# A decoder block on eight cores: the pool projection folded into the input projection's weights

**Profiler page.** One profiled execution on the slowest core, in us unless ns is written; L12 is line 12 of the kernel. 1 busy time (PEld: TensorE's weight loads), 2 busy tenths in 40 slices (PEclk: granted clock), 3 DMA queues, 4 the chain that ended last, 5 costly groups with the idle time before them and its releaser, 6 DMA issues.

```text
span 1618.6 us, 27332 instructions; the slowest of 8 cores (1599.0 to 1618.6 us)
## 1 busy us (share of the span) xinstructions
PE 1332.1 (82%) x8674; PEld 858.5 (53%) x8818; DVE 750.1 (46%) x1993; ACT 591.0 (37%) x1315; POOL 326.3 (20%) x319
## 2 busy tenths in 40 slices
PE   0544345888898989898989898989898999989886
PEld 0111033656565656565656566656566665656554
DVE  0443344434545555454546364645454555554521
ACT  1544323334242425252525242434343433434221
POOL 0000001322222222122222222222222222222221
PEclk9999986999999999999999999999999999999998
DMA  9578833885342525252434334343434343433343
GB/s 206 182 202 197 222 55 79 201 180 141 97 165 80 181 78 171 79 175 80 150 105 142 121 116 134 112 149 105 157 105 157 105 144 110 141 102 119 99 149 117
DMA packets 88492, 218.81 MB, mean 135 GB/s; under 512 B 5768, under 2 KB 5920, under 8 KB 84384
## 3 DMA queue, kind: packets, MB, share of 16 engines
q1 hardware_dynamic: 82704, 194.87, 37.4%
q0 software_dynamic: 5648, 22.19, 8.7%
HBM read 214.05 MB, written 25.17 MB: 148 GB/s over the span
## 4 chain that ended last, share of the span: by engine, by line
PE 54%; DVE 21%; DMA 11%; issue 8%; ACT 3%; POOL 1%; DVEq 1%; SPq 1%; ACTq 0%; POOLq 0%
PE ps L373 18%; PE ps L431 14%; PE ps L352 7%; DMA fc2buf<-fc2s 6%; DMA xb<-wada 5%; PE ps L307 4%; DVE pt L606 4%; PE ps L317 3%; PE ps L323 3%; DVE xb L798 3%; DVE tmpS L670 2%; DVE sm L569 1%; DVE xb L733 1%; POOL yT L244 1%; PE ps L386 1%
## 5 line engine op out<-in xcount | busy, mean ns | idle before, releaser
L431 PE MATMUL ps<-hP,fc_sb 128*128 128x256 bf16 x4096 | 510.5, 282 | 2.4 <-DVE hP L588 2.4
L373 PE MATMUL ps<-fc2buf,hid 128*128 128x512 bf16 x1936 | 474.6, 385 | 25.4 <-DMA fc2buf<-fc2s 13.4
L431 PEld LDWEIGHTS ps<-hP,fc_sb 128*128 128x128 bf16 x4096 | 413.3, 101 | 97.3 <-issue 3.7
L272 POOL TENSOR_TENSOR hid<-rl 128x512 bf16<-128x512 f32 x256 | 272.6, 1065 | 929.9 <-ACT rl L544 926.4
L373 PEld LDWEIGHTS ps<-fc2buf,hid 128*128 128x128 bf16 x2048 | 201.9, 99 | 220.5 <-issue 35.2
L544 ACT ACTIVATE rl<-ps 128x512 f32<-128x512 f32 x256 | 152.8, 597 | 430.6 <-PE ps L431 429.1
L386 PE MATMUL ps<-rl,ones_sb 128*1 128x256 f32 x48 | 24.3, 610 | 114.2 <-DVE rl L741 114.2
L352 PE MATMUL ps<-w_out_sb,yT 128*128 128x512 bf16 x496 | 116.3, 382 | 2.1 <-DVE yT L681 1.3
L528 ACT ACTIVATE xb<-xb,sm 128x256 f32<-128x256 f32 x192 | 78.4, 493 | 105.4 <-DMA xb<-wada 105.4
L452 ACT ACTIVATE hP<-ps,mc 128x128 bf16<-128x128 bf16 x256 | 92.9, 466 | 31.5 <-PE ps L292 31.5
L588 DVE TENSOR_SCALAR hP<-ps,mc 128x128 bf16<-128x128 bf16 x256 | 67.4, 334 | 73.9 <-PE ps L292 73.9
(11 more groups left out here) (82 smaller groups left out, 1286.8 us busy)
## 6 DMA issues: line engine op xcount, KB each, us to landing
fc2buf<-fc2s SPq DMA_DIRECT2D x240, 512.0 KB, 3.8
xb<-wada SPq DMA_DIRECT2D x24, 1024.0 KB, 6.3
xb<-x SPq DMA_DIRECT2D x16, 1024.0 KB, 7.5
out<-xb SPq DMA_DIRECT2D x16, 1024.0 KB, 5.0
fc_sb<-w_fc POOLq DMA_DIRECT2D x4, 2048.0 KB, 18.8
fc2buf<-w_fc POOLq DMA_DIRECT2D x16, 512.0 KB, 7.6
fc2s<-fc2buf SPq DMA_DIRECT2D x16, 512.0 KB, 6.5
w_in_sb<-w_in POOLq DMA_DIRECT2D x2, 1536.0 KB, 23.0
```

The lines of the kernel that those rows point to most:

```text
L272: e.tensor_tensor(out=hid[:, jp % 3, :], in0=rl[:, jp % 2, :], in1=rl[:, jp % 2, :], op=ALU.mult).then_inc(S["g_hid"], 1)
L373: ins = e.matmul(ps[:, 2 * s + hf, :], lhsT=hid[:, jp % 3, jj * T + s * 128:jj * T + (s + 1) * 128], rhs=fc2buf[:, sl, jj, hf * 512:(hf + ...
L431: ins = e.matmul(ps[:, FB[jp % 2], jj * T:(jj + 1) * T], lhsT=fc1_sb[:, k, j * 128:(j + 1) * 128], rhs=h2T[:, k, :], start=(k == 0), stop= ...
```

**Timings so far.**

| | before |
|---|---|
| time, three runs | 1639.35 us median (1619.67 to 1739.86) |
| profiled execution: time / span of its slowest core | 1620.11 us / 1618.6 us |
| mean granted TensorE clock on that core | 0.957 |
| busy in the span: TensorE, VectorE, ScalarE, GpSimd | 1332.1, 750.1, 591.0, 326.3 us |
| L340 pool matmuls: 64, busy / idle before them | 15.6 us / 67.1 us, in 32 waits, on VectorE's spatial eviction (L670) |
| L292 transposes: idle before them | 33.8 us, on ScalarE's normalized rows (L447) |
| L386 conditioning matmuls: idle before them | 114.2 us, on VectorE (L741), prologue |
| L373 second layer: idle before it, on slab loads | 13.4 us |

**Task.**

```python
D_MODEL = 1024; SEQ = 4096; CHUNK = 128; D_FF = 4096
POOL_WINDOWS = (2, 4, 8, 16)          # one group of 128 channels each
...
def spatial_gating(z_a, w_spatial, b_spatial, ln_v_gain, ln_v_bias):
    z_a = gelu(z_a)
    u, v = z_a[..., :512], z_a[..., 512:]
    v = layer_norm(v, ln_v_gain, ln_v_bias)     # then in chunks of 128 tokens, 4 heads
    mixed = einsum("hts,bnshd->bnthd", w_spatial * tril, v) + b_spatial
    return u * mixed

def multiscale_pool(z_b, w_pool, b_pool, pool_scale):
    # per group: mean of the last w tokens (fewer at the start) minus the token
    diff = pooled - z_b
    y = einsum("bsgc,gcd->bsgd", diff, w_pool) + b_pool
    return y * pool_scale

def reference(...):
    shift1, scale1, gate1, shift2, scale2, gate2 = split(silu(c) @ w_ada + b_ada, 6)
    h = rms_norm(x, norm1_pre) * (1.0 + scale1) + shift1
    z = h @ w_in                                # 1024 columns for gating, 512 for pooling
    y_a = spatial_gating(z[..., :1024], ...)
    y_b = multiscale_pool(z[..., 1024:], ...)
    x = x + gate1 * rms_norm(concat([y_a, y_b]) @ w_out, norm1_post)
    h = rms_norm(x, norm2_pre) * (1.0 + scale2) + shift2
    f = square(relu(h @ w_fc1)) @ w_fc2
    return x + gate2 * rms_norm(f, norm2_post)
```

**Patch.** The pool projection is linear, and so is the window sum, so w_pool can be multiplied into the 512 pool columns of w_in. The prologue now loads those columns transposed (wzT, into hP) and the pool scale (psb, into tmpS); in each of the conditioning blocks 8 to 15 TensorE multiplies four 128x128 blocks and VectorE scales them into w_in_sb. The window sums then act on projected values, VectorE writes the result straight into yT, and the bias enters by the last sum. Piece m = 9 is gone. In VectorE's order the last group's window sums stand behind the spatial eviction, and tmpS has two halves. The squares of the first norm and its rstd for tile i + 2 are computed in steps 9 and 12 of tile i; before, those for tile i + 1 were in step 1 of tile i.

```diff
...
+            e.dma_start(out=tmpS[:, 0, :, :].rearrange("p g d -> p (g d)"), in_=psb_d[:, :]).then_inc(S["l_psb"], 16)
...
-                    e.tensor_tensor(out=yT[:, 0:4, s * 128:(s + 1) * 128], in0=tmpS[:],
+                    e.tensor_tensor(out=yT[:, 0:4, s * 128:(s + 1) * 128], in0=tmpS[:, s, :, :],
                                     in1=ubf[:, :, s * 128:(s + 1) * 128], op=ALU.mult).then_inc(S["g_ya"], 1)
...
+            e.dma_start(out=hP[:].rearrange("p a k t -> p (a k t)"), in_=wzT_d[:, :]).then_inc(S["l_wzT"], 16)
             for hh in range(2):
-                e.dma_start(out=w_in_sb[:, hh * 4:(hh + 1) * 4, :],
+                e.dma_start(out=w_in_sb[:, hh * 4:(hh + 1) * 4, 0:1024],
                             in_=win_v[:, hh * 4:(hh + 1) * 4, :]).then_inc(S["l_win%d" % hh], 16)
...
-            elif m == 9:
-                e.wait_ge(S["d_diff"], i + 1)
-                for gp_ in range(2):
-                    e.wait_ge(S["d_evs"], 2 * i + gp_ + 1)
-                    for gg in range(2):
-                        g = gp_ * 2 + gg
-                        ins = e.matmul(ps[:, MB[gp_], gg * T:(gg + 1) * T], lhsT=wpool_sb[:, g, :], rhs=diff[:, g, :],
-                                       start=True, stop=True)
-                    ins.then_inc(S["p_pool"], 1)
...
                 if s == 0:
                     e.wait_ge(S["g_ya"], 2 * i + 2)
-                    e.wait_ge(S["d_evp"], 2 * i + 2)
+                    e.wait_ge(S["d_yb"], 4 * i + 4)
...
                 ins.then_inc(S["p_brd"], 1)
+                if 8 <= b < 16:
...
+                    k = b - 8
+                    if k == 0:
+                        e.wait_ge(S["l_wzT"], 16)
+                        e.wait_ge(S["l_wp"], 16)
+                    if k >= 2:
+                        e.wait_ge(S["d_fold"], 4 * (k - 1))
+                    for g in range(4):
+                        ins = e.matmul(ps[:, 2 + k % 2, g * 128:(g + 1) * 128], lhsT=wzT[:, g, k * 128:(k + 1) * 128],
+                                       rhs=wpool_sb[:, g, :], start=True, stop=True)
+                    ins.then_inc(S["p_fold"], 1)
...
+                        e.wait_ge(S["a_sq1"], 2 * i + (4 if i > 0 else 2))
...
-                    if i + 1 < NT:
+                    if i + 1 < NT and (jp > 1 or i == 0):
                         act_mix(e, i + 1, jp)
+                    if jp == 9 and i + 2 < NT:
+                        act_mix(e, i + 2, 1)
...
             m = g + 1
             w = 1 << m
+            bias = cv[:, C_BB + g:C_BB + g + 1]
...
+            if g > 0:
+                e.wait_ge(S["d_yb"], 4 * i + g)
...
                 step.wait(e)
-                step.up(e.tensor_tensor(out=dst[:, lo:272], in0=src[:, lo:272], in1=src[:, lo - sh:272 - sh], op=ALU.add))
+                if k < m - 1:
+                    step.up(e.tensor_tensor(out=dst[:, lo:272], in0=src[:, lo:272], in1=src[:, lo - sh:272 - sh],
+                                            op=ALU.add))
+                else:
+                    step.up(e.scalar_tensor_tensor(out=dst[:, lo:272], in0=src[:, lo:272], scalar=bias,
+                                                   in1=src[:, lo - sh:272 - sh], op0=ALU.add, op1=ALU.add))
                 src = dst
             step.wait(e)
-            if g == 0 and i > 0:
-                e.wait_ge(S["p_pool"], 2 * i)
-            ins = e.scalar_tensor_tensor(out=diff[:, g, :], in0=src[:, 16:272], scalar=1.0 / w, in1=Z[:, g, 16:272],
-                                         op0=ALU.mult, op1=ALU.subtract)
+            if i > 0:
+                e.wait_ge(S["p_o"], 4 * i)
+            ins = e.scalar_tensor_tensor(out=yT[:, 4 + g, :], in0=Z[:, g, 16:272], scalar=-1.0 * w, in1=src[:, 16:272],
+                                         op0=ALU.mult, op1=ALU.add)
             if i == 0:
                 step.up(ins)
                 oth = pt[:, m % 2, 0:16]
...
-            if g == 3:
-                ins.then_inc(S["d_diff"], 1)
-            else:
-                step.up(ins)
+                step.up(e.scalar_tensor_tensor(out=oth, in0=Z[:, g, 16:32], scalar=-1.0 * w, in1=oth,
+                                               op0=ALU.mult, op1=ALU.add))
+                step.wait(e)
+                ins = e.tensor_scalar(out=yT[:, 4 + g, 0:16], in0=oth, scalar1=bias, scalar2=None, op0=ALU.add)
+            ins.then_inc(S["d_yb"], 1)
...
             elif m == 7:
                 dve_pooling(e, step, i, 2)
-                dve_pooling(e, step, i, 3)
             elif m == 8:
                 for s in range(2):
                     e.wait_ge(S["p_sp"], 2 * i + s + 1)
-                    if 2 * i + s > 0:
-                        e.wait_ge(S["g_ya"], 2 * i + s)
+                    if i > 0:
+                        e.wait_ge(S["g_ya"], 2 * i + s - 1)
                     for h in range(4):
-                        ins = e.scalar_tensor_tensor(out=tmpS[:, h, :], in0=ps[:, MB[s], h * 128:(h + 1) * 128],
+                        ins = e.scalar_tensor_tensor(out=tmpS[:, s, h, :], in0=ps[:, MB[s], h * 128:(h + 1) * 128],
                                                      scalar=cv[:, C_LG + h:C_LG + h + 1], in1=Bt[:, h, :],
                                                      op0=ALU.mult, op1=ALU.add)
                     ins.then_inc(S["d_evs"], 1)
-            elif m == 9:
-                for gp_ in range(2):
-                    e.wait_ge(S["p_pool"], 2 * i + gp_ + 1)
-                    if i > 0:
-                        e.wait_ge(S["p_o"], 4 * i)
-                    for gg in range(2):
-                        g = gp_ * 2 + gg
-                        ins = e.tensor_scalar(out=yT[:, 4 + g, :], in0=ps[:, MB[gp_], gg * T:(gg + 1) * T],
-                                              scalar1=cv[:, C_BP + g:C_BP + g + 1], scalar2=cv[:, C_PS + g:C_PS + g + 1],
-                                              op0=ALU.add, op1=ALU.mult)
-                    ins.then_inc(S["d_evp"], 1)
+                dve_pooling(e, step, i, 3)
...
+                if 8 <= b < 16:
+                    k = b - 8
+                    if k == 0:
+                        e.wait_ge(S["l_psb"], 16)
+                    e.wait_ge(S["p_fold"], k + 1)
+                    for g in range(4):
+                        e.scalar_tensor_tensor(out=w_in_sb[:, k, 1024 + g * 128:1024 + (g + 1) * 128],
+                                               in0=ps[:, 2 + k % 2, g * 128:(g + 1) * 128], scalar=1.0 / (2 << g),
+                                               in1=tmpS[:, 0, g, :], op0=ALU.mult, op1=ALU.mult).then_inc(S["d_fold"], 1)
...
+            e.tensor_tensor(out=cv[:, C_BB:C_BB + 4], in0=cv[:, C_BP:C_BP + 4], in1=cv[:, C_PS:C_PS + 4],
+                            op=ALU.mult).then_inc(S["d_bb"], 1)
...
-                    if i + 1 < NT:
+                    if i + 1 < NT and (jp > 1 or i == 0):
                         dve_mix(e, step, i + 1, jp)
+                    if jp == 12 and i + 2 < NT:
+                        dve_mix(e, step, i + 2, 1)
...
-            rc[g, t] = 1.0 / min(t + 1, w)
+            rc[g, t] = w / min(t + 1, w)
...
-        "w_in": pmaj(inputs["w_in"]),
+        "w_in": pmaj(np.asarray(inputs["w_in"])[:, :1024]),
+        "wzT": np.ascontiguousarray(f(inputs["w_in"])[:, 1024:].T.reshape(4, 128, 1024).transpose(1, 0, 2).reshape(128, 4096)),
+        "psb": np.ascontiguousarray(np.broadcast_to(f(inputs["pool_scale"])[None, :], (128, 512))),
...
```

More of the change, by code:

```diff
@@ L18 @@
 EPS = 1e-6
-C_C, C_N1, C_N2, C_LG, C_LB, C_BP, C_PS, C_RC = 0, 8, 16, 24, 28, 32, 36, 40
-NCV = 40 + 64
+C_C, C_N1, C_N2, C_LG, C_LB, C_BP, C_PS, C_RC, C_BB = 0, 8, 16, 24, 28, 32, 36, 40, 104
+NCV = 40 + 64 + 4
 G1, SH1, G2, SH2 = 32, 0, 40, 16
@@ L43 @@
 SEMS = (
-    "l_cv", "l_g1", "l_g2", "l_bt", "l_ws", "l_mk", "l_id", "l_wp", "l_win0", "l_win1", "l_wout",
+    "l_cv", "l_g1", "l_g2", "l_bt", "l_ws", "l_mk", "l_id", "l_wp", "l_win0", "l_win1", "l_wzT", "l_psb", "l_wout",
     "l_fc1_0", "l_fc1_1", "l_fc1_2", "l_fc1_3",
@@ L48 @@
     "f2p0", "f2p1", "f2p2", "f2w0", "f2w1", "f2w2", "f2r0", "f2r1", "f2r2",
-    "p_mod", "p_brd", "p_bt", "p_tr", "p_z", "p_u", "p_v", "p_sp", "p_pool", "p_o", "p_fc1", "p_fc2",
+    "p_mod", "p_brd", "p_bt", "p_tr", "p_z", "p_u", "p_v", "p_sp", "p_fold", "p_o", "p_fc1", "p_fc2",
     "a_th", "a_prod", "a_wsp", "a_sq1", "a_sq2", "a_h1", "a_h2", "a_t1", "a_t2", "a_z", "a_u", "a_vg", "a_vq",
@@ L55 @@
     "d_sc", "d_acc", "d_row", "d_gp", "d_mc", "d_wm", "d_bt", "d_step", "d_r1", "d_r2", "d_h1", "d_h2", "d_t1",
-    "d_t2", "d_zc", "d_diff", "d_rm", "d_ssms", "d_ssfs", "d_rf", "d_ad", "d_rv", "d_vn", "d_evs", "d_evp", "d_gm", "d_res", "d_gf", "d_resf",
+    "d_t2", "d_zc", "d_yb", "d_fold", "d_bb", "d_rm", "d_ssms", "d_ssfs", "d_rf", "d_ad", "d_rv", "d_vn", "d_evs", "d_gm", "d_res", "d_gf", "d_resf",
     "g_init", "g_ya", "g_hid",
@@ L77, in build @@
     wpool_d = dt_in("wpool", [128, 512])
+    wzT_d = dt_in("wzT", [128, 4096])
+    psb_d = dt_in("psb", [128, 512])
```

(34 more changed lines are left out.)

**Outcome.** Change in run time: -4.4%.

| | before | after |
|---|---|---|
| median of four runs | 1631.72 us (1619.67 to 1739.86) | 1576.55 us (1545.04 to 1723.77) |
| profiled execution | 1620.11 us | 1545.04 us |
| spans of the cores in it | 1599.0 to 1618.6 us | 1528.3 to 1543.3 us |
| granted TensorE clock in it, by core | 0.957 to 0.963 | 0.980 to 0.986 |

The ratio of after to before is 0.9564, with a 95% interval of 0.9447 to 0.9681: 4.4% faster. In some executions of either kernel the cores of one die show a lower clock; the medians contain those, the ratio leaves them out. The forecast of 1530 us was worked out from the profiled 1620, so 1545 is the number to hold against it: 75 us came where 90 were forecast, inside the range of 1500 to 1572.

What follows compares the result with a forecast made beforehand. TensorE was taken to set the end, standing still once per tile ahead of the pool matmuls. From 1620 us, minus 95 for the loop, minus 4 for the first tile, plus 8 for the prologue gave 1529; predicted 1530, range 1500 to 1572.

Steps and rivals of the forecast that it cites:

- Stop and clock: Mid-tile on TensorE: 7.7 us lost to two waits, about 1 us of pool matmuls and some 2.7 us at clock 0.55.
- The tight fit: Ahead of the projection: VectorE's last sums finish about 751.2 us, TensorE arrives at 751.6; up to 1 us may be left.
- the reordering: In VectorE's order: spatial eviction put ahead of the last sums, as part of removing TensorE's stop; no size of its own.
- 6.3 us for each of 15 tiles: In the tile loop: gain from removing TensorE's stop, 95 us in all, as other tiles lose less clock.
- the earlier rstd: Between tiles: should bring little, as the next second-layer matmul waits for a slab queued behind the residual's store; no size.
- The prologue: Before the tiles: eight blocks of folding, 9 us of evictions plus matmuls, half hidden behind weight loads, cost plus 8 us.
- minus 4 for the first tile: In the first, unhidden tile: the change was to save 4 us.
- The rival: TensorE over its 1332 busy us: clock 0.85 instead of 0.96 adds 172 us, about 1700; chance of slower 0.03.

**Why the prediction was nearly right, and where its sum was off.**

**The main cause.** In the middle of each tile TensorE stood waiting for VectorE, and the clock fell behind that stop. Two of the four edits shortened it, and the clock stayed up: the fold, which lets TensorE need VectorE's results one step of the tile later, and the second half of tmpS (the buffer between VectorE's spatial eviction and GpSimd's product), which lets the second eviction run without waiting 1.52 us for that product. The waits at this place were 67.1 us in the kernel before, 50.2 with the fold alone and 27.8 with the fold and the second half. The fold alone took 0.979 of the time before, the fold with the second half 0.9515, and the whole change 0.9564 with an interval of 0.9447 to 0.9681. The whole change with one half of tmpS took 1585 us, against 1545.

**Stop and clock, right.** The prediction read 7.7 us of loss per tile from waits of 1.97 and 2.27 us, about 1 us of pool matmuls, and the next step's matmuls slowed by a granted clock of 0.55, which is near the lower of TensorE's two levels (1.2 of 2.4 GHz). With the waits of the kernel before filled by useless matmuls, the clock behind them was 1.00, the next step took 3.47 us instead of 6.16, and the kernel became 1.8% faster with its dependences as they were: about 30 us of the 75 are clock. The Trainium skill, "TensorE: Matmul & The Clock Gate", section "HAM oscillation — how this bites in real kernels", says that idle gaps which recur in a loop let the clock fall each time, in an example with longer gaps than these. The trace agrees: behind the stop the clock was 0.50 to 0.68 in each of the 15 tiles, and 16 first-layer matmuls took 3.1 to 3.6 us there; they took 1.91 in all 15 when it was filled. The pool matmuls' own work cost nothing that can be told from the spread: with four of the same shape put back per tile, free of dependences, the kernel took 0.9585 of the time before, against 0.9564.

**The tight fit, mis-sized.** The prediction had VectorE end the last window sums at 751.2 us, just as TensorE would come to the projection at 751.6, with up to 1 us left of the wait. It was 1.60 us. The forecast end fits adds of about 0.44 us, as in the kernel before; they took up to 1.2 us, because behind the eviction they run beside GpSimd's products and its squares of the relu: 5.05 us for all the sums instead of 2.72. With the old order the adds were at 0.44 to 0.49 us again, the wait was 1.13 us, and the kernel took 0.9549. So the reordering, which the prediction counted among what removes the stop, gave nothing measurable. ScalarE, whose squares for the norm the change moved to the same place, is not the cause: with the first norm alone put back the sums still took 5.04 us. The Trainium skill, "SBUF — State Buffer", section "SBUF: two separate sides", says that VectorE with two inputs from SBUF and GpSimd reading SBUF share a port pair as an exclusive lock, and whichever starts first holds it for its whole instruction. The trace agrees: the adds with two SBUF inputs grew from 0.44 to 1.2 us, while the evictions, which have one input from PSUM, kept 340 to 346 ns each, also those beside GpSimd's product.

**6.3 us for each of 15 tiles, too much.** From the start of the first tile's first layer to the end, 1346.3 us (272.26 to 1618.6) became 1273.2 (270.13 to 1543.3): 73.1 us, or 4.9 per tile. Besides the 1.60 us above, the boundary between tiles gave back little. The prediction said that the earlier rstd would bring little, since the next second-layer matmuls wait for a slab that is queued behind the store of the residual. That was right, and it was no small matter: the transposes' waits fell from 33.8 to 17.0 us while the slabs' waits rose from 13.4 to 28.8. With the first norm alone put back the ratio was 0.957. With the store issued behind the slab load instead, the slabs' waits vanished and the kernel took 0.9327 of the time before, against 0.9564 for the change as it was.

**The prologue, wrong in sign, small in size.** Forecast were plus 8 us for the fold and minus 4 for the first tile. The first transposes started 0.5 us earlier than before, since the folding fills time in which the conditioning blocks waited for weights: of three waits of 15 to 18 us one is left on the chain, beside a new one of 8.41 us, and the last wait ends at 170.69 us as against 171.36. The four evictions of a block took 0.89 us instead of the 1.13 forecast. The first tile gained 1.7 us. So the forecast of 1529 us came as near as it did in part by luck: 22 us too much gain in the loop, about 6 us too little in the prologue and the first tile.

**The rival, not seen.** A lower clock under denser work would have given 1700 us. The mean granted clock rose instead, from 0.957 to 0.980 on the slowest core.

**The sum.** Waits ahead of the pool matmuls 67.1 us and their work 15.6 went, 31.9 us of waits ahead of the projection came; the first layer became 24.6 us shorter; the transposes wait 16.8 us less; slabs, with those of the first pass (4.6 before, 8.6 after), 19.4 more: minus 72.8 of the 75.3 us between the two spans. The second layer's own time is not in this sum, since the trace before holds 1936 of its 2048 matmuls; so the near agreement is not a proof that nothing else changed.

What stays open: the second half of tmpS in the kernel before, without the fold, was not run.

**What to carry to other kernels.**

Measure a stop by what follows it as well as by its length: where the granted clock falls behind it, shortening the stop a little can give back more than its own time, and useless work in it can help. When several edits go in together, undo them one by one and also add them one by one: here two of four carried all that can be measured, one slowed its own instructions by a collision, and one only changed the name of a wait. Before work is moved to make an engine faster, look at what the other engines do at the new place and time, and at what stands ahead of it in its queue.

**What the hardware showed that was not expected.**

Useless matmuls in a stop made the kernel 1.8% faster. What the clock costs behind a stop is not in proportion to the wait, nor set by the wait alone. With the change, with its old order and with the fold and two halves, the projection's first 16 matmuls took 3.61 us behind all 44 waits of 0.97 to 1.95 us on the profiled core. With the fold alone and with one half of tmpS, behind 30 waits of 2.46 to 3.42 us, they took 5.2 to 5.3 us in 25 tiles and 3.61 in five. The same wait of 2.53 to 2.54 us had either outcome, at a clock of 0.67 or of 1.00; what parts them no run here shows. In the two tiles shown, 1.4 us less wait was worth about 3 us (1.4 of wait and 1.7 of the matmuls behind it).

An add of VectorE with two inputs from SBUF takes 0.44 us alone and up to 1.2 us beside GpSimd in the tile shown; an eviction from PSUM did not change in the same neighbourhood (1.12 us for four alone, 2.15 for eight, the last 0.76 us of them beside GpSimd).
